# Down weights laid out with two neighbouring rows to a partition, and h transposed by every second column

**Profiler page.** One profiled execution on the slowest core, in us unless ns is written; L12 is line 12 of the kernel. 1 busy time (PEld: TensorE's weight loads), 2 busy tenths in 40 slices (PEclk: granted clock), 3 DMA queues, 4 the chain that ended last, 5 costly groups with the idle time before them and its releaser, 6 DMA issues.

```text
span 1309.7 us, 17174 instructions
## 1 busy us (share of the span) xinstructions
PE 1223.9 (93%) x6506; PEld 559.4 (43%) x6506; DVE 383.9 (29%) x856; ACT 288.9 (22%) x723; POOL 29.7 (2%) x39
## 2 busy tenths in 40 slices
PE   7999999999999999898889999999999999988985
PEld 3576663433343333333244557433443333333332
DVE  2565552221222212121232446321222212221114
ACT  0354321221122111121101233221122112111111
POOL 1100000000000000000000000000000000000000
PEclk9999999999999999999989999999999999999998
DMA  8830568999999999999976308689999999999995
GB/s 334 277 129 10 214 248 353 415 418 417 417 417 416 417 418 418 417 418 412 365 300 223 129 10 320 260 349 419 416 416 416 418 418 418 418 416 417 418 411 198
DMA packets 86222, 449.31 MB, mean 343 GB/s; under 512 B 7280, under 2 KB 7408, under 8 KB 54928
## 3 DMA queue, kind: packets, MB, share of 16 engines
q1 hardware_dynamic: 77280, 414.04, 77.9%
q0 software_dynamic: 8880, 34.38, 7.6%
HBM read 447.34 MB, written 1.05 MB: 342 GB/s over the span
## 4 chain that ended last, share of the span: by engine, by line
PE 63%; DMA 30%; DVE 2%; SPq 2%; issue 2%; ACT 1%; DVEq 0%; POOLq 0%
DMA ring<-in_l_exp_up_dram 27%; PE bank L1063 25%; PE bank L616 9%; PE bank L1074 8%; PE bank L938 4%; PE bank L1020 3%; PE bank L1096 3%; PE bank L958 2%; SPq L369 2%; DMA mring<-in_l_w_qkv_dram 1%; PE bank L641 1%; PE bank L1172 1%; PE bank L667 1%; PE bank L628 1%; PE bank L1043 1%
## 5 line engine op out<-in xcount | busy, mean ns | idle before, releaser
L1063 PE MATMUL bank<-ring,xg 128*64 128x512 f32 x2016 | 452.5, 594 | 39.2 <-DMA ring<-in_l_exp_up_dram 39.2
L1063 PEld LDWEIGHTS bank<-ring,xg 128*64 128x64 f32 x2016 | 151.1, 137 | 333.9 <-issue 299.9
L1074 PE MATMUL bank<-ring,pt_sb 128*64 128x512 f32 x1008 | 233.8, 598 | 7.4 <-ACT pt_sb L1399 7.3
L1853 DVE SCALAR_TENSOR_TENSOR mix<-bank,gate_of,mix 128x256 f32<-128x256 f32 x64 | 30.9, 484 | 442.6 <-ACT mix L1392 442.6
L616 PE MATMUL bank<-mring,xT 128*128 128x512 f32 (+1 forms) x320 | 134.9, 579 | 5.1 <-DMA mring<-in_l_w_qkv_dram 2.4
L1867 DVE TENSOR_TENSOR yl<-bank,yh 128x512 fp32r<-128x512 f32 x128 | 88.5, 691 | 159.3 <-ACT yh L1405 159.3
L1392 ACT ACTIVATE mix<-bank 128x256 f32<-128x256 f32 x64 | 24.6, 384 | 462.7 <-PE bank L1063 462.7
L1074 PEld LDWEIGHTS bank<-ring,pt_sb 128*64 128x64 f32 x1008 | 68.6, 136 | 129.7 <-issue 120.2
L1405 ACT ACTIVATE yh<-bank 128x512 fp32r<-128x512 f32 x128 | 76.4, 597 | 184.9 <-PE bank L1074 184.9
L616 PEld LDWEIGHTS bank<-mring,xT 128*128 128x128 f32 x320 | 60.3, 195 | 71.3 <-issue 67.1
L1861 DVE COPY xg<-bank 128x512 f32<-128x512 f32 x64 | 43.8, 690 | 125.0 <-PE bank L1020 125.0
(11 more groups left out here) (228 smaller groups left out, 859.0 us busy)
## 6 DMA issues: line engine op xcount, KB each, us to landing
ring<-in_l_exp_down_dram SPq DMA_DIRECT2D x126, 1024.0 KB, 18.4
ring<-in_l_exp_gate_dram SPq DMA_DIRECT2D x118, 1024.0 KB, 15.2
ring<-in_l_exp_up_dram SPq DMA_DIRECT2D x118, 1024.0 KB, 17.3
mring<-in_l_w_qkv_dram POOLq DMA_DIRECT2D x5, 2048.0 KB, 8.8
mring<-in_l_w_out_dram POOLq DMA_DIRECT2D x4, 2048.0 KB, 8.4
ring<-in_l_exp_gate_dram SPq DMA_DIRECT2D x16, 512.0 KB, 14.3
ring<-in_l_exp_up_dram SPq DMA_DIRECT2D x16, 512.0 KB, 15.5
mring<-in_l_w_in_dram POOLq DMA_DIRECT2D x3, 2048.0 KB, 15.5
```

The source lines that it names most:

```text
L1063: ins = mm(bank[1][b * CAP:(b + 1) * CAP, :], xg[buf][k][:, c:c + CAP], wgu(s)[:, :, k, :], start=(k == 0), stop=(k == KD - 1))
L1074: ins = mm(s_bank[n][b * CAP:(b + 1) * CAP, :], comb[:, buf, j * P + b * CAP:j * P + (b + 1) * CAP], wd(s)[:, j, n * 512:(n + 1) * 512], s ...
L1853: stt(h_sb, bank[1][:, FF:2 * FF], gate_of[:, j:j + 1], sil, ALU.mult, ALU.mult).then_inc(S["h_ready"], 1)
```

**Starting point.**

- median of 3 runs: 1311.55 us (1311.24 to 1313.3)
- the profiled execution's own time: 1311.53 us
- its span in the profile: 1309.7 us
- TensorE (PE) busy: 1223.9 us, 93%
- VectorE (DVE), ScalarE (ACT) busy: 383.9 us, 288.9 us
- bytes moved by DMA: 449.31 MB, mean 343 GB/s
- SyncE's load queue: 77280 packets, 414.04 MB, 77.9% of 16 DMA engines' span
- the chain that ended last: PE 63%, DMA 30%

**Computes.**

```python
h = jax.nn.silu(xb @ w_gate[e]) * (xb @ w_up[e])      # [rows, 256]
return (h @ w_down[e]) * gate[:, None]                # w_down[e] is [256, 1024]
```

**Modification.** The 256 rows of an expert's down weights were loaded as two blocks of 128 rows: partition p held row p and row 128 + p, each of 1024 values (4 KB). Now partition p holds rows 2p and 2p + 1, which lie side by side in memory, 8 KB in one stretch. The sum over rows stays the same if `h` is split in the same way, so the first transposition takes the even columns of `h` and the second the odd ones. The shared expert's down weights (a load of its own) are not touched.

```diff
                 def load_down(s, d_src):
-                    sp.dma_start(wd(s), d_src.rearrange("(j p) d -> p j d", p=P)).then_inc(S[f"dn_in{s}"], 16)
+                    sp.dma_start(wd(s), d_src.rearrange("(p j) d -> p j d", p=P)).then_inc(S[f"dn_in{s}"], 16)
...
                     pe.wait_ge(S["h_ready"], at + 1)
                     for j in range(2):
-                        ins = pe.transpose(bank[1][:, j * P:(j + 1) * P], h_sb[:, j * P:(j + 1) * P], ident)
+                        ins = pe.transpose(bank[1][:, j * P:(j + 1) * P], h_sb[:, j::2], ident)
                     return ins
```

**Predicted.** The load queue was taken to bound the expert loop: 116 down loads saving 0.065 us each give 7.5 us, less half a microsecond for the start, with the transposition hidden. Predicted 1304.5 us, range 1300.5 to 1310.5.

**Effect.** The edit hardly moved the run time (-0.23%).

| | before | after |
|---|---|---|
| median of 12 runs each | 1311.0 us (1309.77 to 1313.3) | 1308.42 us (1304.23 to 1309.44) |
| ratio after / before, 95% interval | | 0.9977 [0.9968, 0.9986] |
| the profiled execution | 1311.53 us, span 1309.7 us | 1306.46 us, span 1304.6 us |
| packets of SyncE's queue | 77280 | 60896 |

By the medians the kernel is 2.6 us faster, by the ratio 3.0 us (1.8 to 4.2 by the interval), where 6.5 to 7 were forecast. The profiled execution is among the faster ones of the changed kernel, 2 us under its median; phases inside it are the thing to compare, not its whole span.

A forecast was written before the change was run, and what follows sets the result against it.

The forecast's parts named there:

- What bounds the expert loop: Expert loop, steady part: the load queue sets the pace (417 to 418 GB/s); TensorE is busy 34.64 and 36.29 of 40 us.
- Its count of packets there: Load queue, 300 to 500 us: 7,958 less 1,274 packets between 2 and 8 KB, taken as 26 down loads times 256.
- The price of a piece: Expert loop's queue: 8 KB pieces alone run at 420.6 GB/s, so a down load takes 2.49 instead of 2.56 us.
- 7.5 us less a half: Both layers: 116 down loads x 0.065 us = 7.5 us, less half a microsecond for the start, where TensorE is fuller.
- the price of 4 KB pieces, 410 GB/s: Near each layer's end, almost only 4 KB pieces remain and the full queue moves 410 GB/s.
- The 411 GB/s read beside it: Second reading for the 4 KB pieces near a layer's end: 411 GB/s over 600 to 625 us.
- That is on the path to the end: Expert loops: the 7.5 us saved shorten the kernel, since TensorE has over 3 us of idle in 40 to give.
- a few more nanoseconds: h's transposition: 128 weight loads of 140 ns, reading every second column, each slow slightly and vanish in TensorE's waits.
- The rival that was named: h's transposition: 140 ns loads double, all 18 us shows, giving 1322 us; chance of slower by over 0.2%: 0.07.

**Why the prediction was wrong.**

The forecast was a gain of 7.0 us; the kernel gained 2.6 us by the medians.

**What bounds the expert loop: right.** The prediction said that the load queue sets the pace and TensorE has idle time to give. Over 300 to 500 us the queue stayed full and its rate rose from 417 to 421 GB/s, and the expert phases got shorter. (Its count of packets there, 6,684 between 2 and 8 KB, is 28 more than 26 loads of 256, which changes nothing.)

**The price of a piece: right.** It said that 8 KB pieces alone would run at 420.6 GB/s, and that this is worth 7.5 us less a half over both layers. In the two traces the expert phases, from a layer's first expert matmul to its last scatter, went from 468.9 to 465.6 us and from 469.5 to 465.8 us, 7.0 us in all. That it came out to the tenth is in part luck. In the profiles of three more kernels with nearly all down loads in 8 KB pieces the two phases together gave 5.6, 7.4 and 8.4 us. And the price of 4 KB pieces, 410 GB/s, was read over 5 us; over 610 to 620 us, with a single 8 KB packet in it, it was 408, by which the same sum would give 9.6 us, an estimate. The 411 GB/s read beside it, over 600 to 625 us, holds 296 packets of 8 KB, a quarter of its bytes, so it is no price of 4 KB pieces alone.

**"That is on the path to the end": this step failed.** The sum took what the expert loops save as what the kernel saves, and had no term for the place where down loads run beside another queue. There is one, between the layers. SyncE issues six loads of 1 MB for layer 1, two of them down weights, just before and while GpSimd's queue loads 2 MB chunks of QKV weights that TensorE needs at once. This is the main cause of the smaller gain: there the DMA engines serve the two queues packet for packet. In 6 us with both busy SyncE's and GpSimd's queues moved 297 and 294 packets before, 1.23 and 1.20 MB, and 219 and 218 packets after, 1.60 and 0.89 MB. Longer packets thus took bandwidth from the load that the chain of waits hangs on. The QKV chunk landed 21.16 us after its issue in place of 19.54, TensorE waited 4.1 us for it in place of 2.4, and after that longer idle time the granted clock fell to 1.2 GHz a second time, so that the next 64 matmuls took 29.43 us in place of 27.73. Together that is 3.3 us of the 7.0. The clock's part does not come every time: in the profile of the kernel with 8 KB loads and h transposed by neighbouring columns the wait was 3.4 us, the clock did not fall again, and the stretch between the expert phases grew by 1.5 us. The Trainium skill, in "DMA: Bandwidth & Descriptors", section "Queues, rings and completion order", says that each DMA engine takes turns between the queue rows it has work for, a whole packet at a time; by that rule a queue with packets twice as long gets about twice the bytes. The trace agrees with the turns, 219 and 218 packets, and with 1.60 against 0.89 MB, 1.8 times, as 24 of the packets counted there were under 512 B. It differs in what a turn holds: the page gives a packet typically 9 to 17 descriptors, and in these traces the turns are single packets of 4 or 8 KB, which alternate one by one.

The experiments isolate this. With only the two down loads between the layers turned back to 4 KB pieces, 126 others staying at 8 KB, the kernel took 1305.44 us, 3.0 us less than the changed kernel and close to the 1304.5 forecast; the intervals of these two (0.9945 to 0.9972 and 0.9968 to 0.9986 of the kernel before) just touch. With only those two at 8 KB in the kernel before, it took 1314.66 us against 1311.25, slower by 3.4 us (ratio 1.0022 [1.0013, 1.0031]). And with h transposed by neighbouring columns in both, turning the two loads back took the kernel from 1306.61 to 1302.67 us, ratios 0.9970 [0.9958, 0.9982] and 0.9940 [0.9928, 0.9952], which do not overlap. The kernel before held the warning too: from 664.85 to 668.85 us, with SyncE on its 8 KB gate and up loads, the queues moved 144 and 146 packets, 1.03 and 0.58 MB.

**The transposition: its size was off, and its cost is not settled.** The prediction allowed "a few more nanoseconds" for each weight load of h's transposition; they went from 141 to 208 ns. Alone, in the kernel before, the strided read cost nothing that could be measured (ratio 0.9999 [0.9990, 1.0007]), and TensorE's waits for expert weights were 4.1 us shorter. Beside the faster loads, where these waits are shorter already (28.9 us in the changed kernel, 39.2 before), halves of neighbouring columns made the gain 2.0 and 2.4 us larger by the medians (0.9 and 2.4 by the ratios) in two pairs of kernels, and the expert phases of the profiles 1.4 and 1.8 us shorter. In each pair the intervals overlap, so a cost of up to some 2 us is possible and not shown. The rival that was named, weight loads twice as long and all of it visible, 18 us, did not come.

**The sum, in the end.** 7.0 us gained in the expert phases, what the strided read costs there already taken off, less 3.3 us between them, is 3.7. With 1.3 us before the first experts, which is scatter, and 0.1 at the end this makes up the 5.1 us between the two spans. The measured gain, 2.6 us by the medians and 3.0 by the ratio, has the interval 1.8 to 4.2; the profiled execution was 2.0 us under its kernel's median, and where the others were longer is not shown.

**What to carry to other kernels.**

Where two queues are busy at once, the size of a packet is, as these traces show for 4 and 8 KB, also the queue's share of the bandwidth: look for every place where a load whose packets grow runs beside one that the chain waits for, and keep them small there. To issue such a load later may serve as well; that was not tried. A gain worked out from a steady part holds for that part; walk the change's other call sites in the trace before calling it the kernel's. A longer wait costs its own length and, if the clock falls after it, that of slower matmuls on top, here 1.7 us each.

**What the runs showed of the hardware.**

With a full queue the 8 KB pieces moved 421 GB/s where a mix with a third of the bytes in 4 KB pieces moved 417, and stretches of almost only 4 KB pieces 410 (over 5 us) and 408 (over 10 us). With two queues busy, packets went one for one: 1.23 and 1.20 MB in 6 us with nearly all packets of 4 KB, 1.60 and 0.89 MB with 8 KB on one queue and 4 KB on the other. A load of GpSimd's queue whose stretches in memory were 2 KB went in packets of 4 KB. A TensorE weight load of 128 x 128 float32 with every second column took 208 ns against 141 for neighbouring columns, and its matmul 288 against 273. A wait of 4.1 or 4.5 us for the QKV chunk was followed by a second fall of the clock in two traces, one of 3.4, 2.6, 2.4, 2.3 or 1.7 us in none.
